# Two norms normalised in eleven steps, with the first halves of three blocks ahead of the second root

## Chip, cores and metric

The kernel runs on one core of one Trainium2 chip. The metric is device time in microseconds (us). All arithmetic is float32; a product `u @ w` is made as three matrix multiplies of rounded parts (high × high, low × high, high × low).

## What is computed

Two transformer layers on 512 tokens of width 1024: first a hybrid layer (neighbourhood attention, a gated linear attention, a gated feed-forward), then a second one (sparse attention, a convolution branch, a SwiGLU feed-forward) whose norms are modulated by a vector `c`. The two norms in question are those of the second layer:

```
def rmsnorm_2(x, g):
    y = xf * lax.rsqrt(jnp.mean(xf * xf, axis=-1, keepdims=True) + EPS) * g.astype(jnp.float32)
...
mod = c_act @ w_ada[l] + b_ada[l]
...
h = modulate(rmsnorm_2(x, norm_mix_g[l]), sh_m, sc_m)
proj = h @ w_in[l]
...
h = modulate(rmsnorm_2(x, norm_ffn_g[l]), sh_f, sc_f)
a, b = jnp.split(h @ w_ffn_in[l], 2, axis=-1)
```

## The kernel before

Activations lie feature-major: `h` is 128 partitions × 8 K-blocks (`KD = 8`) × 528 columns, of which 512 (`SEQ`) are tokens of this part. Weights come as units of 128 × 1024 through a ring of four (`RING`): a DMA loads `raw`, ScalarE (ACT) rounds it to `whi` (L1114), GpSimd (POOL) makes `wlo = raw - whi` (L401), and TensorE (PE) uses unit `n` for one output tile of 128 × 512 by 24 products (8 K-blocks × 3 parts, line L482) into the PSUM tensor `G`, which holds two tiles. Each engine runs its own instruction list, written out by hand in the order in which it stands; semaphores join them.

A norm goes like this. ACT squares the blocks of `h` (L1451, L1154); PE sums the squares over the partitions with a matrix of ones into `B4`, half 0 of the tokens into bank 0, half 1 into bank 1; ACT takes the root by a Ln and an Exp (`rstd`); then for every K-block k VectorE (DVE) makes `ub = h * gain * rstd` (L1665), ACT makes `uhi = round(ub + shift)` (L1180), and DVE makes `ulo = ub + shift - uhi` (L1674). PE waits for `ulo` of block k (`split_ready`) before it multiplies block k into the first two output tiles at once (`two_tiles`, 6 products per block); every later tile finds all blocks ready.

The two norms that the change touches:

- `"mix2"`, the norm ahead of the tiles `u2`, at 720 to 748 us of the trace. Its squares are summed by `mix2_sums(0)` and `mix2_sums(1)` (L917), each 8 matmuls of 256 columns (two records of the trace each). Between and behind them PE multiplies the vector `c` into its third and fourth modulation part, `mod_part(2, ..)` and `mod_part(3, ..)` (L903: 8 matmuls of one column, two records each).
- `"ffn2"`, the norm ahead of the tiles `ffn_in2`, at 1119 to 1136 us. The last tile of `out2` is made and added to `h` by halves (`add_residual`, L2259; `residual_tiles`); its sums by halves are L438 and L443.

Both take the root of half 0 and that of half 1 before any block is normalised: `"mix2"` in one piece of 512 columns (L1143, L1146), `"ffn2"` by halves (L1163, L1169). Both then normalise eight blocks of 512 columns in `normalise`. Ahead of the first two tiles PE runs multiplies of constants whose result is never read, `keep_running(5)` and `keep_running(8)` (L410, 256 columns, two records each). `hi_through(n)` makes ACT round all weight units up to `n`, wherever it is called.

## Time and profile before

| | us |
|---|---|
| median of 3 runs | 1505.55 |
| lowest and highest of them | 1505.48, 1507.39 |
| the profiled execution | 1505.81 |
| its span (first to last instruction) | 1504.0 |
| TensorE busy | 1473.2 (98% of the span) |
| VectorE busy | 791.5 (53%) |
| ScalarE busy | 562.2 (37%) |
| GpSimd busy | 541.5 (36%) |
| mean granted TensorE clock, share of full speed | 0.997 |

The profiled execution took 1.8 us more than its span, which lies around the first and the last instruction. The granted clock is 0.50 where TensorE runs at its lower level of 1.2 GHz and 1.00 at 2.4 GHz.

### The profile page before, as it was taken

The page shows a single profiled execution, that of the slowest core. Times are in us where ns is not written, and L with a number is a line of the kernel's source. Part 1 is how long each engine was busy: PE and PEld are TensorE (multiplying, and loading weights), DVE is VectorE, ACT ScalarE, POOL GpSimd, SP SyncE. Part 2 cuts the span into 40 slices and gives each one's busy share as a digit, 9 for nine tenths or more (in the row PEclk, how much of TensorE's full clock was granted, in tenths as well). Part 3 has the DMA queues.
Part 4 walks back from the last instruction along what each step waited for, and adds up shares of the span by engine and source line. Part 5 has one row for each costly group of instructions (what it writes and reads, how often), then busy time and mean ns, then how long its engine had stood idle before and what let it go on. Part 6 is the DMA issues. An engine that isn't in the chain of part 4 may idle for free.

```text
span 1504.0 us, 21292 instructions
## 1 busy us (share of the span) xinstructions
PE 1473.2 (98%) x8974; PEld 1258.8 (84%) x8974; DVE 791.5 (53%) x1131; ACT 562.2 (37%) x880; POOL 541.5 (36%) x229
## 2 busy tenths in 40 slices
PE   9999999999999999999999999999999999999998
PEld 8988787899999999888888767677787888888887
DVE  4823545446666666444799689862444344331113
ACT  6432434453222222322522364455434333333221
POOL 3320211223444444444144323223333444444442
PEclk9999999999999999999999999999999999999999
DMA  6210221112222224876222212212223332322332
GB/s 237 85 57 29 83 69 43 57 57 85 97 87 97 86 93 163 283 263 220 84 86 101 85 56 84 71 43 85 85 84 116 109 126 102 129 92 98 98 112 84
DMA packets 44734, 154.96 MB, mean 103 GB/s; under 512 B 4992, under 2 KB 7680, under 8 KB 44640
## 3 DMA queue, kind: packets, MB, share of 16 engines
q1 hardware_dynamic: 43984, 150.99, 29.6%
q10 hardware_dynamic: 656, 2.62, 0.5%
q8 instruction: 71, 1.16, 0.3%
q14 instruction: 23, 0.19, 0.0%
HBM read 151.36 MB, written 2.10 MB: 102 GB/s over the span
## 4 chain that ended last, share of the span: by engine, by line
PE 76%; DVE 5%; ACT 1%; issue 1%; DMA 0%; DVEq 0%; SPq 0%; ACTq 0%
PE G L482 71%; DVE scb L2135 1%; DVE small L2134 1%; PE B L996 1%; PE B L903 1%; PE B L1020 1%; PE B L968 1%; PE B L410 0%; DMA ada_in<-ada 0%; PE G L1007 0%; PE B L452 0%; PE B L443 0%; DVE S L2184 0%; DVE B L2180 0%; DVE scb L2137 0%
## 5 line engine op out<-in xcount | busy, mean ns | idle before, releaser
L401 POOL TENSOR_TENSOR wlo<-raw,whi 128x1024 fp32r<-128x1024 f32 x224 | 540.9, 2417 | 939.7 <-ACT whi L1114 939.5
L482 PE MATMUL G<-uhi,whi 128*128 128x258 f32 (+3 forms) x1896 | 528.7, 330 | 9.8 <-DVE qna L1788 1.7
L482 PE MATMUL G<-ulo,whi 128*128 128x258 f32 (+3 forms) x1896 | 516.7, 324 | 0.0
L482 PE MATMUL G<-uhi,wlo 128*128 128x258 f32 (+3 forms) x1896 | 516.0, 324 | 0.0
L482 PEld LDWEIGHTS G<-uhi,whi 128*128 128x128 f32 x1896 | 317.0, 189 | 69.4 <-issue 30.8
L1114 ACT ACTIVATE whi<-raw 128x1024 fp32r<-128x1024 f32 x226 | 238.4, 1055 | 292.0 <-DMA raw<-wstream 179.8
L482 PEld LDWEIGHTS G<-uhi,wlo 128*128 128x128 f32 x1896 | 317.7, 189 | 29.3
L482 PEld LDWEIGHTS G<-ulo,whi 128*128 128x128 f32 x1896 | 317.2, 189 | 27.5
L482 PE MATMUL G<-yhi,whi 128*128 128x512 f32 (+1 forms) x396 | 147.0, 371 | 0.0
L482 PE MATMUL G<-yhi,wlo 128*128 128x512 f32 (+1 forms) x396 | 146.3, 370 | 0.0
L482 PE MATMUL G<-ylo,whi 128*128 128x512 f32 (+1 forms) x396 | 146.3, 370 | 0.0
L2019 DVE TENSOR_TENSOR yf<-tv,tg 128x512 f32<-128x512 f32 x22 | 27.7, 1261 | 135.1 <-ACT tg L1192 135.1
L482 PEld LDWEIGHTS G<-yhi,whi 128*128 128x128 f32 x396 | 74.7, 189 | 13.5
L482 PEld LDWEIGHTS G<-ylo,whi 128*128 128x128 f32 x396 | 74.6, 188 | 13.5
L482 PEld LDWEIGHTS G<-yhi,wlo 128*128 128x128 f32 x396 | 74.6, 188 | 13.4
L2104 DVE SCALAR_TENSOR_TENSOR B<-z,vec,B 128x512 f32<-128x512 f32 x116 | 80.0, 752 | 1.1
L2247 DVE SCALAR_TENSOR_TENSOR h<-G,small,h 128x512 f32<-128x512 f32 x14 | 10.4, 750 | 117.6 <-PE G L482 117.6
L2043 DVE SCALAR_TENSOR_TENSOR B<-ada_in,small,B 128x1024 f32<-128x1024 f32 x30 | 38.7, 1289 | 44.6 <-DMA ada_in<-ada 43.2
L2021 DVE TENSOR_TENSOR ylo<-yf,yhi 128x512 fp32r<-128x512 f32 x22 | 52.4, 2381 | 16.5 <-ACT yhi L1428 16.5
L1989 DVE TENSOR_TENSOR ag<-G,rstdf 128x516 f32<-128x516 f32 x22 | 15.3, 696 | 54.2 <-PE G L482 54.2
L1689 DVE TENSOR_TENSOR rstd<-rstd,sq 128x512 f32<-128x512 f32 (+2 forms) x25 | 25.4, 1016 | 24.6 <-ACT sq L1130 24.6
L1192 ACT ACTIVATE tv<-G 128x512 f32<-128x512 f32 x22 | 13.2, 599 | 60.9 <-PE G L482 60.9
(316 smaller groups left out, 1536.7 us busy)
## 6 DMA issues: line engine op xcount, KB each, us to landing
raw<-wstream SPq DMA_DIRECT2D x226, 512.0 KB, 3.4
ada_in<-ada SPq DMA_DIRECT2D x40, 512.0 KB, 6.0
ada_late<-ada SPq DMA_DIRECT2D x8, 512.0 KB, 3.6
h<-hT SPq DMA_DIRECT2D x8, 264.0 KB, 3.6
out<-res SPq DMA_DIRECT2D x8, 256.0 KB, 2.2
biasn<-bias SPq DMA_DIRECT2D x2, 960.0 KB, 7.2
biasn<-bias ACTq DMA_DIRECT2D x2, 960.0 KB, 4.7
scan_keep<-scanm SPq DMA_DIRECT2D x1, 528.0 KB, 6.3
```

Source lines behind the costliest of these rows:

```text
L401: pool.tensor_tensor(wlo[:, i, :], raw[:, i, :], whi[:, i, :].bitcast(F32), ALU.subtract)\
L482: ins = pe.matmul(dst[:, x, 0:xw], w[:, slot, b * P:(b + 1) * P], u[:, k, off + x0:off + x0 + xw], start=(first and i == 0 and j == 0), st ...
L903: last = pe.matmul(B4[:, 2 if part < 2 else 3, KD * part + k:KD * part + k + 1], acc[:, k * P:(k + 1) * P], ones[:, 0:1], start=True, stop ...
L968: pe.matmul(B4[:, e % 4, 0:P * (b + 1)], qi2[par * 64:(par + 1) * 64, j // 2, P * b:P * (b + 1)], ki2[par * 64:(par + 1) * 64, 0:P * (b + ...
L996: last = pe.matmul(B4[:, par, 0:P * (b + 1)], q2[par * 64:(par + 1) * 64, m, P * b:P * (b + 1)], k2[par * 64:(par + 1) * 64, m, 0:P * (b + ...
L1114: act.activation(whi[:, m % RING, :], raw[:, m % RING, :], ACT.Copy).then_inc(s["unit_hi"], 1)
L1689: dve.tensor_tensor(acc[:, 0:W], sq[:, 0, 0:W] if k == 1 else acc[:, 0:W], sq[:, k % depth, 0:W], ALU.add)\
L1989: dve.tensor_tensor((av, ag)[half][:, p % 3, 0:FT].rearrange("p (x w) -> p x w", x=2), G[:, t % 2, 0:2, 0:FT // 2], rstdf[:, :].rearrange( ...
L2019: dve.tensor_tensor(y, value, tg[:, x, :], ALU.mult).then_inc(s["yf_done"], 1)
L2021: dve.tensor_tensor(ylo[:, p, :], y, yhi[:, p, :].bitcast(F32), ALU.subtract)\
L2043: ins = dve.scalar_tensor_tensor(part if k < KD - 1 else acc[:, :], block[:, :], csilu[:, k:k + 1], part, ALU.mult, ALU.add)
L2104: dve.scalar_tensor_tensor(B4[:, j, :], z, w, B4[:, j, :], ALU.mult, ALU.add).then_inc(s["tap_done"], 1)
```

## The change

1. Both norms are cut into eleven steps, `STEPS`: blocks 0, 1, 2 with token columns 0 to 255, then the same blocks with columns 256 to 511, then blocks 3 to 7 with all 512. The three first steps need only the root of half 0. DVE, ACT and PE all follow this list (`norm_step`, `low_step`, `high_step`, `two_tiles_by_steps`); in one half step PE makes 6 products of 256 columns.
2. `"mix2"` takes its root by halves too (`mix2_root`): half 0 between the squares of half 1, half 1 behind the first three `high_step`.
3. `"ffn2"`: DVE's first normalising step stands ahead of the second half of the last residual tile, and ACT's first two `high_step` ahead of the second root.
4. `mod_part(3, ..)` moves ahead of `mix2_sums(1)`.
5. `keep_running(5)` and `keep_running(8)` are left out.
6. The rounding of unit `u2 + 3` moves from between the squares to behind the sixth step.

```diff
+        EARLY = 3
+        STEPS = [(k, 0, HW) for k in range(EARLY)] + [(k, HW, HW) for k in range(EARLY)] + [(k, 0, SEQ) for k in range(EARLY, KD)]
...
+            def two_tiles_by_steps(n, t, group):
...
+                for i, (k, c0, w) in enumerate(STEPS):
+                    split_ready(group, i)
+                    for x in range(2):
+                        last = product(G[:, (t + x) % 2, 0:1, c0:c0 + w], (n + x) % RING, [(k, k)], uhi, ulo, c0, w,
+                                       first=(i == 0), last=(k == KD - 1))
...
             mod_part(2, ada_acc[2])
+            mod_part(3, ada_acc[3])
             mix2_sums(1)
-            mod_part(3, ada_acc[3])
-            keep_running(5)
-            two_tiles(U0["u2"], T0["u2"], lambda k: split_ready("mix2", k), W=SEQ)
+            two_tiles_by_steps(U0["u2"], T0["u2"], "mix2")
...
             sum_half("ffn2", 1)
-            keep_running(8)
             ffn_in("ffn_in2", "ffn2", SEQ)
...
             for k in range(KD):
                 mix2_square(1, k)
-                if k in (2, 5):
-                    hi_through(U0["u2"] + 2 + k // 5)
+                if k == 2:
+                    hi_through(U0["u2"] + 2)
+                if k == 4:
+                    mix2_root(0)
...
-            root("mix2")
             act.wait_ge(s["modv_done"], 1)
-            high("mix2", "mix2", 0, lambda k: mod[:, k:k + 1])
+            for i in range(EARLY):
+                high_step("mix2", i)
+            mix2_root(1)
+            for i in range(EARLY, len(STEPS)):
+                high_step("mix2", i)
+                if i == EARLY + 2:
+                    hi_through(U0["u2"] + 3)
...
+                    elif norm == "ffn2":
+                        high_step(norm, 1)
                     root_half(norm, half)
+                    if half == 0 and norm == "ffn2":
+                        high_step(norm, 0)
...
+            def norm_step(norm, i):
...
+                if i == 0:
+                    dve.wait_ge(s["half_step"], MIX2_ROOT + 1 if norm == "mix2" else HALF_SQUARED["ffn2"] + 2)
+                elif i == EARLY:
+                    dve.wait_ge(s["rstd_done"], NORMS[norm][0] + 1)
+                if i >= 2:
+                    dve.wait_ge(s["ulo_done"], SPLITS[norm] + i - 1)
+                dve.scalar_tensor_tensor(ub[:, i % 2, 0:w], h[:, k, META + c0:META + c0 + w], gain, rstd[:, c0:c0 + w],
+                                         ALU.mult, ALU.mult).then_inc(s["u_done"], 1)
...
+            def normalise(norm, first):
+
+                for i in range(first, len(STEPS) + 1):
+                    if i < len(STEPS):
+                        norm_step(norm, i)
+                    if i >= 1:
+                        low_step(norm, i - 1)
...
                     else:
+                        if norm == "ffn2":
+                            norm_step(norm, 0)
                         dve.wait_ge(s["unit_used"], U0[name] + per * KD)
```

How the instructions stand on PE around the norm `"mix2"`, before (L917 the sums of squares, L903 the modulation parts, L410 the constants, L482 the products into the two tiles):

```order
L917 MATMUL B<-sqh,ones 128x256 [waits sqh_done] x8
L903 MATMUL B<-ones,ada_acc_115 128x1 [waits ada_used]
L903 MATMUL B<-ones,ada_acc_115 128x1 x7
L917 MATMUL B<-sqh,ones 128x256 [waits sq_done] x8
L903 MATMUL B<-ones,ada_acc_116 128x1 [waits ada_used]
L903 MATMUL B<-ones,ada_acc_116 128x1 x7
L410 MATMUL B<-vec,ones 128x256 x5
L482 MATMUL G<-uhi,whi 128x512 [waits evac_done,unit_split,ulo_done]
L482 MATMUL G<-ulo,whi 128x512
L482 MATMUL G<-uhi,wlo 128x512
```

and now (L938 the sums, L924 the modulation parts, L487 the products):

```order
L938 MATMUL B<-sqh,ones 128x256 [waits sqh_done] x8
L924 MATMUL B<-ones,ada_acc_115 128x1 [waits ada_used]
L924 MATMUL B<-ones,ada_acc_115 128x1 x7
L924 MATMUL B<-ones,ada_acc_116 128x1 [waits ada_used]
L924 MATMUL B<-ones,ada_acc_116 128x1 x7
L938 MATMUL B<-sqh,ones 128x256 [waits sq_done] x8
L487 MATMUL G<-uhi,whi 128x256 [waits evac_done,unit_split,ulo_done]
L487 MATMUL G<-ulo,whi 128x256
L487 MATMUL G<-uhi,wlo 128x256
L487 MATMUL G<-uhi,whi 128x256
L487 MATMUL G<-ulo,whi 128x256
L487 MATMUL G<-uhi,wlo 128x256
L487 MATMUL G<-uhi,whi 128x256 [waits ulo_done]
```

Both modulation parts now stand between the two sums, no constants follow, and the first products are 256 columns wide.

On ACT at the same norm, before (L1451 squares, L1114 roundings of weights, L1143 and L1146 the root, L1180 the high parts):

```order
L1451 ACTIVATE sqh<-h 128x256 [waits h_done] x3
L1114 ACTIVATE whi<-raw 128x1024 [waits unit_in3]
L1451 ACTIVATE sqh<-h 128x256 [waits h_done] x3
L1114 ACTIVATE whi<-raw 128x1024 [waits unit_in0]
L1451 ACTIVATE sqh<-h 128x256 [waits h_done] x2
L1483 DMA dtab<-consts 128x896
L1484 DMA caus<-consts 128x128
L1143 ACTIVATE rstd_156<-B,vec 128x512 [waits sq_used]
L1146 ACTIVATE rstd_156<-rstd_156 128x512 [waits ln_done]
L1180 ACTIVATE uhi<-ub_155,small 128x512 [waits u_done,modv_done]
L1180 ACTIVATE uhi<-ub_155,small 128x512 [waits u_done] x7
```

and now (L1476 squares, L1133 roundings, L1201 and L1207 a half root, L1194 the high parts):

```order
L1476 ACTIVATE sqh<-h 128x256 [waits h_done] x2
L1201 ACTIVATE rstd_156<-B,vec 128x256 [waits sq_used]
L1207 ACTIVATE rstd_156<-rstd_156 128x256 [waits half_step]
L1476 ACTIVATE sqh<-h 128x256 [waits h_done] x3
L1510 DMA dtab<-consts 128x896
L1511 DMA caus<-consts 128x128
L1194 ACTIVATE uhi<-ub_155,small 128x256 [waits u_done,modv_done]
L1194 ACTIVATE uhi<-ub_155,small 128x256 [waits u_done] x2
L1201 ACTIVATE rstd_156<-B,vec 128x256 [waits sq_used]
L1207 ACTIVATE rstd_156<-rstd_156 128x256 [waits ln_done]
L1194 ACTIVATE uhi<-ub_155,small 128x256 [waits u_done] x3
L1133 ACTIVATE whi<-raw 128x1024 [waits unit_in0]
L1194 ACTIVATE uhi<-ub_155,small 128x512 [waits u_done] x5
```

The root of half 0 stands behind the fifth square, three high parts stand ahead of the root of half 1, and one rounding of weights stands between the sixth and the seventh high part.

On DVE at the norm `"ffn2"`, before (L2259 the residual of the last tile by halves, L1665 normalising, L1674 low parts):

```order
L2259 SCALAR_TENSOR_TENSOR h<-G,small,h 128x256 [waits unit_used]
L1665 SCALAR_TENSOR_TENSOR ub_109<-h,small,rstd_110 128x512 [waits half_step,rstd_done,h_done]
L1665 SCALAR_TENSOR_TENSOR ub_109<-h,small,rstd_110 128x512
L1674 SCALAR_TENSOR_TENSOR ulo<-ub_109,small,uhi 128x512 [waits uhi_done]
L1665 SCALAR_TENSOR_TENSOR ub_109<-h,small,rstd_110 128x512 [waits ulo_done]
L1674 SCALAR_TENSOR_TENSOR ulo<-ub_109,small,uhi 128x512 [waits uhi_done]
```

and now (L2303 the residual, L1701 normalising, L1709 low parts):

```order
L2303 SCALAR_TENSOR_TENSOR h<-G,small,h 128x256 [waits tile_half]
L1701 SCALAR_TENSOR_TENSOR ub_109<-h,small,rstd_110 128x256 [waits half_step]
L2303 SCALAR_TENSOR_TENSOR h<-G,small,h 128x256 [waits unit_used]
L1701 SCALAR_TENSOR_TENSOR ub_109<-h,small,rstd_110 128x256 [waits h_done]
L1709 SCALAR_TENSOR_TENSOR ulo<-ub_109,small,uhi 128x256 [waits uhi_done]
L1701 SCALAR_TENSOR_TENSOR ub_109<-h,small,rstd_110 128x256 [waits ulo_done]
L1709 SCALAR_TENSOR_TENSOR ulo<-ub_109,small,uhi 128x256 [waits uhi_done]
L1701 SCALAR_TENSOR_TENSOR ub_109<-h,small,rstd_110 128x256 [waits ulo_done,rstd_done]
L1709 SCALAR_TENSOR_TENSOR ulo<-ub_109,small,uhi 128x256 [waits uhi_done]
L1701 SCALAR_TENSOR_TENSOR ub_109<-h,small,rstd_110 128x256 [waits ulo_done]
```

One normalising step stands ahead of the second residual half, and the fourth (the first of a second half) is the one that waits for the second root; the low part of the third step is queued behind it. From there DVE stands at `"mix2"` as it does here.

## Rows read from the trace of the kernel before

**Rows 1.** The page: TensorE's line of part 1 and part 4's shares by engine

```profile
PE 1473.2 (98%) x8974; PEld 1258.8 (84%) x8974; DVE 791.5 (53%) x1131; ACT 562.2 (37%) x880; POOL 541.5 (36%) x229
...
PE 76%; DVE 5%; ACT 1%; issue 1%; DMA 0%; DVEq 0%; SPq 0%; ACTq 0%
```

**Rows 2.** Timeline of PE, norm "mix2" (start us, length us, engine, line, what)

```profile
721.29 3.62 PE L917 MATMUL B<-sqh,ones 128*128 128x256 f32 x16
724.74 1.84 PE L903 MATMUL B<-ones,ada_acc 128*128 128x1 f32 x16
726.45 2.84 PE L917 MATMUL B<-sqh,ones 128*128 128x256 f32 x12
729.61 1.13 PE L917 MATMUL B<-sqh,ones 128*128 128x256 f32 x4 [0.33 <-ACT sqh L1451]
730.58 1.84 PE L903 MATMUL B<-ones,ada_acc 128*128 128x1 f32 x16
732.28 4.09 PE L410 MATMUL B<-vec,ones 128*128 128x256 f32 x10
736.02 0.58 PE L482 MATMUL G<-uhi,whi 128*128 128x512 f32 x1
...
745.94 0.39 PE L482 MATMUL G<-uhi,whi 128*128 128x512 f32 x1
```

**Rows 3.** Timeline of ACT, norm "mix2": last squares and the root

```profile
729.47 0.40 ACT L1451 ACTIVATE sqh<-h 128x256 f32<-128x256 f32 x1
730.78 0.69 ACT L1143 ACTIVATE rstd<-B,vec 128x512 f32<-128x512 f32 x1 [0.92 <-PE B L917]
```

**Rows 4.** Timeline of DVE, norm "mix2": last residual, normalising, low parts

```profile
728.29 0.75 DVE L2080 TENSOR_TENSOR h<-h,G 128x256 f32<-128x256 f32 x2
732.16 1.42 DVE L1665 SCALAR_TENSOR_TENSOR ub<-h,small,rstd 128x512 f32<-128x512 f32 x2 [3.13 <-ACT rstd L1146]
733.77 0.75 DVE L1674 SCALAR_TENSOR_TENSOR ulo<-ub,small,uhi 128x512 fp32r<-128x512 f32 x1 [0.19 <-ACT uhi L1180]
...
742.47 1.63 DVE L1674 SCALAR_TENSOR_TENSOR ulo<-ub,small,uhi 128x512 fp32r<-128x512 f32 x2
```

**Rows 5.** Stretches of 1 us (busy us by engine, then PEclk, DMA share, GB/s)

```profile
732.00:733.00 1.00, 1.00 (x6) 0.90 (x6) 0.84 (x2) 0.13 (x1) 0.00 (x0) 0.78 0.03 7
733.00:734.00 1.00, 1.00 (x4) 0.80 (x3) 0.81 (x2) 0.99 (x2) 0.00 (x0) 0.50 0.00 0
...
736.00:737.00 1.00, 1.00 (x6) 0.84 (x5) 1.00 (x2) 0.27 (x2) 0.00 (x0) 1.00 0.00 0
```

**Rows 6.** Timeline of PE, norm "ffn2"

```profile
1120.52 3.62 PE L410 MATMUL B<-vec,ones 128*128 128x256 f32 x16
...
1132.83 0.45 PE L482 MATMUL G<-uhi,whi 128*128 128x512 f32 x1
...
1134.29 0.39 PE L482 MATMUL G<-uhi,whi 128*128 128x512 f32 x1
```

**Rows 7.** Timeline of ACT, norm "ffn2": the second root

```profile
1120.72 0.47 ACT L1163 ACTIVATE rstd<-B,vec 128x256 f32<-128x256 f32 x1 [0.79 <-PE B L443]
1121.23 0.42 ACT L1169 ACTIVATE rstd<-rstd 128x256 f32<-128x256 f32 x1
```

**Rows 8.** Timeline of DVE, norm "ffn2"

```profile
1119.00 0.48 DVE L2259 SCALAR_TENSOR_TENSOR h<-G,small,h 128x256 f32<-128x256 f32 x1 [2.68 <-PE G L482]
1121.73 1.42 DVE L1665 SCALAR_TENSOR_TENSOR ub<-h,small,rstd 128x512 f32<-128x512 f32 x2 [2.25 <-ACT rstd L1169]
...
1131.98 1.63 DVE L1674 SCALAR_TENSOR_TENSOR ulo<-ub,small,uhi 128x512 fp32r<-128x512 f32 x2
```

**Rows 9.** Timeline of PE: products of 256 columns, second and last of 54

```profile
713.38 0.28 PE L482 MATMUL G<-ylo,whi 128*128 128x256 f32 x1
...
719.55 0.28 PE L482 MATMUL G<-yhi,wlo 128*128 128x256 f32 x1
```

**Rows 10.** The page, part 5: ScalarE's roundings of weights

```profile
L1114 ACT ACTIVATE whi<-raw 128x1024 fp32r<-128x1024 f32 x226 | 238.4, 1055 | 292.0 <-DMA raw<-wstream 179.8
```

More of the change, by code:

```diff
@@ L302, in build @@
         HW = SEQ // 2
-        HALF_SQUARED = {"mix_post": 2, "ffn_post": 6, "ffn2": 9, "final": 12}
-        SPLITS = {"mix_pre": 0, "mix": 8, "ffn_pre": 16, "mix2": 24, "ffn2": 32}
+        HALF_SQUARED = {"mix_post": 2, "ffn_post": 6, "ffn2": 11, "final": 14}
+        MIX2_ROOT = 9
+        EARLY = 3
+        STEPS = [(k, 0, HW) for k in range(EARLY)] + [(k, HW, HW) for k in range(EARLY)] + [(k, 0, SEQ) for k in range(EARLY, KD)]
+        SPLITS = {"mix_pre": 0, "mix": 8, "ffn_pre": 16, "mix2": 24, "ffn2": 24 + len(STEPS)}
         GLA_FIRST = (4, 5, 6, 7, 0, 1, 2, 3)
@@ L512, in _ @@
             keep_running(11, warm, warm)
+            def two_tiles_by_steps(n, t, group):
+                for x in range(2):
+                    unit_ready(n + x)
+                    tile_free(t + x)
+                for i, (k, c0, w) in enumerate(STEPS):
+                    split_ready(group, i)
+                    for x in range(2):
+                        last = product(G[:, (t + x) % 2, 0:1, c0:c0 + w], (n + x) % RING, [(k, k)], uhi, ulo, c0, w,
+                                       first=(i == 0), last=(k == KD - 1))
+                        if k == KD - 1:
+                            last.then_inc(s["unit_used"], 1)
             two_tiles(U0["z"], T0["z"], lambda k: split_ready("mix_pre", k))
@@ L1134, in root @@
                 r, W = NORMS[norm]
-                nh, hw = norm_halves(W) if norm != "mix2" else (2, HW)
+                nh, hw = norm_halves(W)
                 rstd = scratch(norm)[2]
@@ L1138, in root @@
                     act.wait_ge(s["ss_ps"], ADDED.index(norm) + 1)
-                elif norm == "mix2":
-                    act.wait_ge(s["sq_used"], KD + 2)
                 else:
@@ L1170, in root_half, with high_step, mix2_root @@
                     .then_inc(s["half_step" if half == 0 else "rstd_done"], 1)
-            def high(group, norm, off, shift=None):
-                W = NORMS[norm][1]
-                for k in range(KD):
-                    act.wait_ge(s["u_done"], KD * {"mix2": 0, "ffn2": 1}[norm] + k + 1)
-                    if shift is None:
-                        ins = act.activation(uhi[:, k, off:off + W], scratch(norm)[1][:, k % 2, 0:W], ACT.Copy)
-                    else:
-                        ins = act.activation(uhi[:, k, off:off + W], scratch(norm)[1][:, k % 2, 0:W], ACT.Identity,
-                                             bias=shift(k))
-                    ins.then_inc(s["uhi_done"], 1)
+            def high_step(norm, i):
+                k, c0, w = STEPS[i]
+                shift = mod[:, k:k + 1] if norm == "mix2" else mod[:, 24 + k:25 + k]
+                act.wait_ge(s["u_done"], len(STEPS) * {"mix2": 0, "ffn2": 1}[norm] + i + 1)
+                act.activation(uhi[:, k, c0:c0 + w], scratch(norm)[1][:, i % 2, 0:w], ACT.Identity, bias=shift)\
+                    .then_inc(s["uhi_done"], 1)
+            def mix2_root(half):
+                rstd = rstd4[:, HW * half:HW * half + HW]
+                act.wait_ge(s["sq_used"], KD + half + 1)
+                act.activation(rstd, B4[:, half, 0:HW], ACT.Ln, bias=v("eps"), scale=1.0 / D)\
+                    .then_inc(s["half_step" if half == 0 else "ln_done"], 1)
+                if half == 0:
+                    act.wait_ge(s["half_step"], MIX2_ROOT)
+                else:
+                    act.wait_ge(s["ln_done"], NORMS["mix2"][0] + 1)
+                act.activation(rstd, rstd, ACT.Exp, scale=-0.5).then_inc(s["half_step" if half == 0 else "rstd_done"], 1)
             def tile_ready(n):
@@ L1628, in residual_tiles @@
                         hi_through(U0[name] + per * KD + RING - 2)
+                    elif norm == "ffn2":
+                        high_step(norm, 1)
                     root_half(norm, half)
+                    if half == 0 and norm == "ffn2":
+                        high_step(norm, 0)
             residual_tiles("out2", 1, "ffn2")
-            high("ffn2", "ffn2", 0, lambda k: mod[:, 24 + k:25 + k])
+            for i in range(2, len(STEPS)):
+                high_step("ffn2", i)
             for p in range(JF):
@@ new lines, in norm_step @@
+            def norm_step(norm, i):
+                k, c0, w = STEPS[i]
+                _sq, ub, rstd = scratch(norm)
+                gain = gm2[:, k:k + 1] if norm == "mix2" else gf2[:, k:k + 1]
+                if i == 0:
[6 more added lines that the diff above has]
+                                         ALU.mult, ALU.mult).then_inc(s["u_done"], 1)
@@ L2081, in _ @@
                            .then_inc(added, 1)
-            normalise("mix2", "mix2", 0, META, lambda k: gm2[:, k:k + 1], lambda k: mod[:, k:k + 1])
+            normalise("mix2", 0)
             link(dve.memset(z2[:, :, 0:CONV_W - 1], 0.0))
```

38 lines of the change are left out of this document (12 added, 26 removed).

## Prediction

> **What bounds the kernel now.** I read the page first, then the timelines of PE, DVE and ACT at the two norms, then the granted clock in short stretches. TensorE is busy for 98% of the span and holds 76% of the chain that ended last, DVE 5% [rows 1]. So only time in which PE is held up at the two norms is to be had; work on ACT, DVE or POOL counts through that alone.
>
> At "ffn2" PE is held by DVE. The constants end at 1120.52 + 3.62 = 1124.14; the products of block 6 start at 1132.83, those of block 7 at 1134.29 [rows 6]. DVE normalises from 1121.73; its last two low parts start at 1131.98 and end at 1133.61 [rows 8]. The first of these (block 6) ends 0.75 later, at 1132.73 (length of one: rows 4), and PE starts on it 0.10 later. From one step's low part to the next DVE takes 1.45: six steps from 733.77 to 742.47 [rows 4], and PE follows at that pace, as its own six products need a little less.
>
> At "mix2" PE is held by its constants. The first low part is ready at 733.77 + 0.75 = 734.52 [rows 4], yet the products start at 736.02 [rows 2]. The ten records of constants take 736.02 - 732.28 = 3.74, or 0.374 each [rows 2]; at "ffn2" sixteen of the same kind take 3.62, or 0.226 each [rows 6]. The granted clock says why: 0.78 in the stretch from 732, 0.50 from 733, and 1.00 again from 736 [rows 5]. It fell some 2 us into a stretch in which PE had waited 0.33, made four sum records and then sixteen one-column multiplies [rows 2]. From 736.02 on PE runs behind DVE and never catches up: block 7 starts at 745.94 [rows 2], DVE has finished at 742.47 + 1.63 = 744.10 [rows 4].
>
> **The change part by part.**
>
> *Half steps on DVE.* One 512-wide operation takes 0.75 [rows 4], one 256-wide of the same kind 0.48 [rows 8], so 0.27 less; a half step costs 1.45 - 2 × 0.27 = 0.91. The second of a pair starts 1.42 - 0.75 = 0.67 behind the first at 512 columns [rows 4], 0.40 at 256.
>
> Let t be the moment at which the second root lets DVE go. Before, block 0 is normalised at t, its low part starts at t + 1.6 (732.16 to 733.77), and that of block 6 six steps later: ready at t + 11.0 (1121.73 to 1132.73). After, the three first-half normalisings are already done at t. What is left is three second halves: the seventh normalising (block 3, wide) starts at t + 3 × 0.91 = t + 2.73. The low part ahead of it in the queue starts at + 0.67 and lasts 0.48, which makes t + 3.88; with 0.03 between them (what is left of the pace, 1.45 - 0.67 - 0.75) block 4 starts at t + 3.91, blocks 5, 6, 7 at t + 5.36, 6.81, 8.26. The low part of block 6 starts 0.67 behind block 7's normalising and ends at t + 9.68. So block 6 is ready 11.0 - 9.68 = 1.32 sooner against the same root. Only this much, because the third low part is queued behind the step that waits for the second root, and only two half steps reach PE before it.
>
> *"ffn2".* t does not move. The added normalising step ahead of the second residual needs the first half root, which ACT ends well before 1119.00, and it delays DVE by next to nothing, since that residual waited 2.68 for PE [rows 8]. ACT's two high parts lie ahead of the Ln at 1120.72, for which ACT had waited 0.79 [rows 7]. The constants go, but they held PE for nothing: block 0 was ready at t + 1.6 + 0.75 = 1124.08, and they ended at 1124.14. **Gain 1.32.**
>
> *"mix2", the move of `mod_part(3)`.* Before, the second sums start at 726.45 and their last record ends at 729.61 + 1.13 = 730.74, after a wait of 0.33 for a square; the Ln starts at 730.78 [rows 2, 3]. After, both modulation parts run from 724.74 on, 1.71 each (726.45 - 724.74), so the sums start at 728.16 and sixteen records end 3.62 later as the first sixteen did [rows 2], at 731.78. ACT's squares were done at 729.47 + 0.40 = 729.87 [rows 3] and are not later now: the half root put in between costs 0.9 (0.47 + 0.42, [rows 7]), but a rounding of 1.055 [rows 10] that stood there has moved away. Thus PE's sums end the wait, 1.04 later than before. From the Ln to DVE's start the half root takes 1121.73 - 1120.72 = 1.01 [rows 7, 8], where the whole one took 732.16 - 730.78 = 1.38 [rows 3, 4]. So t = 731.78 + 0.04 + 1.01 = 732.83. DVE ends its residual at 729.04 [rows 4], in time for the three first halves.
>
> *"mix2", the products.* Block 6 ready at 732.83 + 9.68 = 742.51, PE on it at 742.61, on block 7 another 1.46 later as at "ffn2" (1132.83 to 1134.29, [rows 6]): 744.07 against 745.94. That is 1.87 gained, if the clock stays up.
>
> *The clock.* It will not, I think. Before, sixteen one-column records behind a thin stretch were enough for 0.50 [rows 2, 5]. After, thirty-two of them stand in a row, 3.42 us in which PE's array does next to nothing, and the sums follow. I place the low stretch on the sums. Before it lasted from about 732.6 to 736.0, some 3.4 us [rows 5]. At the low level PE does 0.226 / 0.374 = 0.60 of its work, so 3.4 us lose 3.4 × 0.40 = 1.35. This moves t, since the second root waits for the sums, and all behind it. Bounds: no loss if the clock holds; 16 × (0.374 - 0.226) = 2.37 if all sixteen records run low. I take 1.35, the length of the one low stretch at this place in the trace. **Gain 1.87 - 1.35 = 0.52.**
>
> The Trainium skill (TensorE: Matmul & The Clock Gate, Part 1) says that the throttled state is the default and that array activity releases it; by that rule it speaks against both moving the one-column multiplies together and dropping the constants. The rows agree for the first: the fall came behind such multiplies.
>
> *Halved products.* 256-wide ones start every (719.55 - 713.38) / 52 = 0.119 [rows 9], so a half step of six takes 0.71 against DVE's 0.91; hidden, and the 36 of them cost 0.1 more than 18 wide ones only where PE is late, which it isn't before the wide steps. The rounding moved behind the sixth step takes 1.055 of ACT [rows 10] in a place where two low parts are still queued on DVE; it starts after block 2's last high part, some 0.5 behind t + 1.82 + 0.48, and ends at about t + 3.8, when block 3 has been normalised for 0.3. The seventh high part (0.7 long, about the 0.75 of DVE's) is then ready at t + 4.5, and its low part is due at t + 3.91 + 0.67 = t + 4.58. Unit u2 + 3 is wanted only after a whole further tile. If ACT slips there, up to 0.3 is lost.
>
> **Sum.** 1505.81 (profiled) - 1.32 - 0.52 = 1503.97. The median of the runs lies 0.26 under the profiled execution, so 1503.7.
>
> **Rivals.**
> - *The clock holds* over the sums, or falls where PE waits anyway. For it: the constants' low stretch came only in one place of two. Against: twice as many one-column multiplies. Both gains in full: 1505.55 - 1.32 - 1.87 = 1502.4.
> - *The low clock eats more*: all sixteen sum records low, so "mix2" loses 0.50 and "ffn2" alone gains, or a new half-step wait takes most of it: 1505.55 - 1.32 + 0.50 = 1504.7. For it: the idle of PE between half steps (0.2 in each 0.91) follows straight on. A change that does nothing at all, 1505.5, belongs here.
> - *Slower*: the waits between half steps, without constants, keep the clock low through the five wide steps at both norms. 60 products, each 0.232 (a sixth of 1.39, the pace from 736.02 to 745.94, [rows 2]), take 0.374 / 0.226 = 1.65 times as long: 0.151 × 60 = 9.1, so about 1512.8. It decides from some 30 such products at the low level. Against: in a half step PE is busy 0.71 of 0.91, and the one low stretch ended while PE was simply kept busy [rows 5].
>
> **How the numbers follow.** A measurement tells about 0.2% (3.0 us) from no change, so faster means under 1502.5 and slower over 1508.6. Forecast 0.48, clock holds 0.25, eats more 0.22, slower 0.05. The range takes the first three, from 1502.2 (clock holds, 0.2 of luck in PE's short issue gaps) to 1505.3; the slower case and part of the no-gain end stay outside. Under 1502.5 lies a little over half of the second rival, 0.15, and another 0.09 for waits of PE that I have valued too low: 0.24. Slower 0.05, the rest 0.71.
>
> **What would show it.** Right, if in the changed trace the second sums of "mix2" (L938) start about 3.4 behind the first ones' end and take 4.5 to 5.5 instead of 3.6 with a granted clock near 0.5; if block 7's wide products start about 0.5 sooner at "mix2" and, against the end of the sums, 1.3 sooner at "ffn2"; if DVE's half steps come every 0.9. Wrong, if the sums run at full clock, if the clock falls inside the steps, if a rounding or a high part on ACT ends a wait of DVE, or if the gain of 0.5 at "mix2" is given back at the softmax further on, where PE waits for DVE.

## The result, and the profile after

| | before | changed |
|---|---|---|
| median of 17 runs each, one chip, us | 1504.65 | 1509.19 |
| lowest and highest | 1501.80, 1508.71 | 1506.29, 1512.13 |
| ratio, 95% interval | | 1.0029 [1.0023, 1.0036] |
| profiled execution, its span | 1505.81, 1504.0 | 1510.77, 1509.0 |
| mean granted clock in it | 0.997 | 0.994 |

The change makes the kernel slower by 0.29% (4.4 us by that ratio, 4.5 between the medians), where I had forecast 1.8 us less. The page of the changed kernel, parts 1 and 4, beside [rows 1]:

```profile
PE 1472.5 (98%) x8984; PEld 1258.4 (83%) x8984; DVE 799.6 (53%) x1143; ACT 563.7 (37%) x888; POOL 541.7 (36%) x229
...
PE 75%; DVE 6%; ACT 1%; issue 1%; DMA 1%; DVEq 0%; SPq 0%; ACTq 0%
```

TensorE is busy for 0.7 us less than before in a span 5 us longer, and DVE's part of the chain has grown from 5% to 6%: PE is idle for longer, although its 26 records of constants (4.09 + 3.62 us) are gone from the busy time. To find where, I cut both executions at the same events of PE, each taken at the start of its record:

| stretch (us) | before | changed | difference |
|---|---|---|---|
| start of the span to the first sum of `"mix2"` | 721.29 | 721.51 | +0.22 |
| to the first product of the third `u2` tile ("mix2" below) | 26.29 | 29.70 | +3.41 |
| to the last product of `out2` | 371.10 | 372.54 | +1.44 |
| to the first product of the third `ffn_in2` tile ("ffn2" below) | 17.24 | 17.15 | -0.09 |
| to the end | 368.08 | 368.11 | +0.03 |

The loss is in "mix2"; the gain of "ffn2" did not come; and 1.44 lies between the two. The timeline of PE in the changed kernel (columns as in [rows 2]), "mix2" and then "ffn2":

```profile
721.51 3.62 PE L938 MATMUL B<-sqh,ones 128*128 128x256 f32 x16
724.96 3.63 PE L924 MATMUL B<-ones,ada_acc 128*128 128x1 f32 x32
728.45 5.39 PE L938 MATMUL B<-sqh,ones 128*128 128x256 f32 x16
...
735.77 0.39 PE L487 MATMUL G<-uhi,whi 128*128 128x256 f32 x1 [0.51 <-DVE ulo L1709]
...
742.34 0.78 PE L487 MATMUL G<-uhi,whi 128*128 128x512 f32 x1 [2.58 <-DVE ulo L1709]
742.92 0.63 PE L487 MATMUL G<-ulo,whi 128*128 128x512 f32 x1
...
1126.31 0.70 PE L448 MATMUL B<-sq,ones 128*128 128x256 f32 x2 [1.85 <-ACT sq L1171]
...
1133.41 0.50 PE L487 MATMUL G<-uhi,whi 128*128 128x512 f32 x1 [0.47 <-DVE ulo L1709]
```

Two things are new. The second sums take 5.39 where the first, the same sixteen records, take 3.62. And ahead of the first wide step PE waits 2.58 for a low part at "mix2", but 0.47 for the same one at "ffn2". The timeline of DVE shows what it was doing:

```profile
734.83 0.48 DVE L1701 SCALAR_TENSOR_TENSOR ub<-h,small,rstd 128x256 f32<-128x256 f32 x1 [2.68 <-ACT rstd L1207]
...
737.58 0.75 DVE L1701 SCALAR_TENSOR_TENSOR ub<-h,small,rstd 128x512 f32<-128x512 f32 x1
...
738.76 2.86 DVE L1701 SCALAR_TENSOR_TENSOR ub<-h,small,rstd 128x512 f32<-128x512 f32 x1
741.55 0.74 DVE L1709 SCALAR_TENSOR_TENSOR ulo<-ub,small,uhi 128x512 fp32r<-128x512 f32 x1
...
1123.62 1.79 DVE L1701 SCALAR_TENSOR_TENSOR ub<-h,small,rstd 128x256 f32<-128x256 f32 x1 [2.57 <-ACT rstd L1186]
1125.33 0.47 DVE L2303 SCALAR_TENSOR_TENSOR h<-G,small,h 128x256 f32<-128x256 f32 x1
```

DVE was not waiting: one normalising operation took 2.86 instead of 0.75, and the early one of "ffn2" 1.79 instead of 0.48. The timeline of ACT at "mix2", and then that of GpSimd at both places:

```profile
737.60 1.04 ACT L1133 ACTIVATE whi<-raw 128x1024 fp32r<-128x1024 f32 x1
738.55 0.71 ACT L1194 ACTIVATE uhi<-ub,small 128x512 fp32r<-128x512 f32 x1
```

```profile
738.72 2.36 POOL L406 TENSOR_TENSOR wlo<-raw,whi 128x1024 fp32r<-128x1024 f32 x1 [9.35 <-ACT whi L1133]
...
1122.75 2.38 POOL L406 TENSOR_TENSOR wlo<-raw,whi 128x1024 fp32r<-128x1024 f32 x1 [4.09 <-ACT whi L1133]
```

Both long operations begin inside one of GpSimd's subtractions (738.72 to 741.08; 1122.75 to 1125.13) and end shortly behind it: DVE's 738.76 + 2.86 = 741.62, 1123.62 + 1.79 = 1125.41. The subtraction is what follows the rounding on ACT that the change moved behind the sixth step. At "ffn2" the rounding is where it was, but DVE's first step now stands under its subtraction. The residual half behind it starts 1.3 late, and PE's last sum waits 1.85, against 0.59 ahead of the same record at 1119.99 before.

The stretches of 1 us of the changed kernel (columns as in [rows 5]):

```profile
730.00:731.00 1.00, 1.00 (x4) 0.79 (x3) 0.30 (x2) 0.79 (x2) 0.00 (x0) 0.50 0.71 125
...
743.00:744.00 1.00, 1.00 (x4) 0.81 (x3) 0.96 (x3) 0.72 (x1) 0.00 (x0) 0.50 0.00 0
...
975.00:976.00 1.00, 1.00 (x4) 0.71 (x4) 0.97 (x2) 0.70 (x4) 0.00 (x0) 0.50 0.00 0
```

Between 700 and 1200 us three low stretches, each 3.4 us long, begin at 728.7 (on the second sums), 742.4 (behind the wait of 2.58, on the wide products: they start 0.43 apart instead of 0.23) and 974.5 (in the softmax, behind a wait for DVE). Before, there was one, at 732.6. (Each of the two executions has one more ahead of 700 us, at 12 in the changed kernel and at 268 before; they belong to the first row of the table.)

### The profile page after: what moved, and what is told of

Read it like the earlier page. It is cut to its first block, busy times and chain, and to the rows that moved or that the text cites. A ratio compares the mean times of both kernels' runs of the same rounds, so it can differ in the third digit from the quotient of the medians.

```text
span 1509.0 us, 21333 instructions
## 1 busy us (share of the span) xinstructions
PE 1472.5 (98%) x8984; PEld 1258.4 (83%) x8984; DVE 799.6 (53%) x1143; ACT 563.7 (37%) x888; POOL 541.7 (36%) x229
## 4 chain that ended last, share of the span: by engine, by line
PE 75%; DVE 6%; ACT 1%; issue 1%; DMA 1%; DVEq 0%; SPq 0%; ACTq 0%
PE G L487 70%; DVE scb L2177 1%; DVE small L2176 1%; PE B L924 1%; DVE ub L1701 1%; PE B L938 1%; PE B L1016 1%; PE B L1040 1%; PE B L988 1%; PE G L1027 0%; PE B L457 0%; DMA ada_in<-ada 0%; DVE ulo L1709 0%; DVE S L2226 0%; DVE B L2222 0%
## 5 line engine op out<-in xcount | busy, mean ns | idle before, releaser
L487 PE MATMUL G<-uhi,whi 128*128 128x258 f32 (+4 forms) x1908 | 532.8, 330 | 14.9 <-DVE ulo L1709 4.3
L487 PE MATMUL G<-ulo,whi 128*128 128x258 f32 (+4 forms) x1908 | 520.0, 324 | 0.0
L487 PE MATMUL G<-uhi,wlo 128*128 128x258 f32 (+4 forms) x1908 | 519.0, 323 | 0.0
L487 PEld LDWEIGHTS G<-uhi,whi 128*128 128x128 f32 x1908 | 320.2, 190 | 75.3 <-issue 30.4
L487 PEld LDWEIGHTS G<-uhi,wlo 128*128 128x128 f32 x1908 | 320.9, 190 | 29.1
L1133 ACT ACTIVATE whi<-raw 128x1024 fp32r<-128x1024 f32 x226 | 238.2, 1055 | 284.2 <-DMA raw<-wstream 171.9
L487 PEld LDWEIGHTS G<-ulo,whi 128*128 128x128 f32 x1908 | 320.2, 189 | 27.4
L487 PE MATMUL G<-yhi,whi 128*128 128x512 f32 (+1 forms) x396 | 146.9, 371 | 0.0
L487 PE MATMUL G<-yhi,wlo 128*128 128x512 f32 (+1 forms) x396 | 146.3, 369 | 0.0
L487 PE MATMUL G<-ylo,whi 128*128 128x512 f32 (+1 forms) x396 | 146.3, 369 | 0.0
L487 PEld LDWEIGHTS G<-yhi,wlo 128*128 128x128 f32 x396 | 74.6, 188 | 13.6
L487 PEld LDWEIGHTS G<-ylo,whi 128*128 128x128 f32 x396 | 74.6, 188 | 13.5
L487 PEld LDWEIGHTS G<-yhi,whi 128*128 128x128 f32 x396 | 74.6, 188 | 13.5
L1731 DVE TENSOR_TENSOR rstd<-rstd,sq 128x512 f32<-128x512 f32 (+2 forms) x25 | 28.7, 1149 | 24.6 <-ACT sq L1149 24.6
```

The source lines that it names most:

```text
L487: ins = pe.matmul(dst[:, x, 0:xw], w[:, slot, b * P:(b + 1) * P], u[:, k, off + x0:off + x0 + xw], start=(first and i == 0 and j == 0), st ...
L1133: act.activation(whi[:, m % RING, :], raw[:, m % RING, :], ACT.Copy).then_inc(s["unit_hi"], 1)
L1731: dve.tensor_tensor(acc[:, 0:W], sq[:, 0, 0:W] if k == 1 else acc[:, 0:W], sq[:, k % depth, 0:W], ALU.add)\
```

## The experiments

Stretches are always those of the table above, read from each kernel's profiled execution. Ratios are to the kernel before on the same chip.

| kernel | median us (before) | ratio, 95% interval | "mix2" | "ffn2" | between |
|---|---|---|---|---|---|
| before, again | 1505.22 | one execution | 26.29 | 17.22 | 371.02 |
| changed, again | 1510.91 | one execution | 29.71 | 17.40 | 371.10 |
| e1 rounding at the end | 1506.92 (1504.88) | 1.0012 [1.0003, 1.0021] | 26.22 | 17.27 | 372.68 |
| e2 part 3 back | 1508.03 (1504.88) | 1.0015 [1.0006, 1.0024] | 26.65 | 17.26 | 371.08 |
| e3 "ffn2" rounding early | 1508.35 (1504.88) | 1.0026 [1.0016, 1.0036] | 29.70 | 16.04 | 372.04 |
| e4 = e1 + e2 + e3 | 1504.69 (1504.88) | 0.9996 [0.9987, 1.0005] | 24.53 | 16.02 | 372.14 |
| e5 = e1 + e2 + late "ffn2" rounding | 1503.31 (1505.48) | 0.9985 [0.9976, 0.9994] | 24.54 | 16.28 | 371.01 |
| e6 = e5 + constants | 1503.82 (1505.01) | 0.9992 [0.9983, 1.0001] | 24.54 | 16.75 | 371.05 |
| b1 before + part 3 moved | 1506.77 (1505.48) | 1.0010 [1.0001, 1.0018] | 28.01 | 17.23 | 371.02 |
| b2 before + rounding in the norm | 1506.23 (1505.48) | 1.0005 [0.9997, 1.0014] | 26.71 | 17.25 | 371.00 |
| b3 before, no constants | 1509.02 (1505.48) | 1.0029 [1.0016, 1.0042] | 27.03 | 19.54 | 372.54 |
| c1 changed + constants | 1510.87 (1505.01) | 1.0036 [1.0023, 1.0050] | 29.71 | 19.81 | 371.11 |

Three medians lie outside what was expected below: e4 (1504.69 against 1502 to 1504.5), b3 (1509.02 against 1506 to 1508) and c1 (1510.87 against 1508 to 1510). The stretches are those of one execution each, and that one is not always typical: e2's is the fastest of its eleven executions, e6's the slowest of twelve.

**e1: the rounding of `u2 + 3` behind the last step.** My theory: this rounding's subtraction stretches DVE's operation. Rival: the operation is slow for a reason of its own, or the low clock alone makes the loss.

```
-                if i == EARLY + 2:
+                if i == len(STEPS) - 1:
                     hi_through(U0["u2"] + 3)
```

> The changed kernel, with the rounding of unit u2+3 moved from behind the sixth step to behind the eleventh, so that GpSimd's subtraction (2.36 us) starts when VectorE has finished the norm. Theory P (VectorE's normalising operation stands still while GpSimd subtracts): the 2.86 us operation in the norm mix2 falls back to 0.75, low parts of blocks 3 to 7 come every 1.45, the first wide product follows the last half step within 0.9 us instead of 2.6, the low stretch of the clock inside the wide steps goes with the stall; 2.1 to 3.5 us less than the changed kernel, so about 1506 to 1507 where that has 1509. Theory C (the lost time is the lower clock alone, from thin half steps without constants): the operation keeps its 2.86 or the time stays within 0.5 us of 1509.

The timeline of e1, DVE, PE and POOL:

```profile
739.25 0.75 DVE L1701 SCALAR_TENSOR_TENSOR ub<-h,small,rstd 128x512 f32<-128x512 f32 x1
740.72 0.50 PE L487 MATMUL G<-uhi,whi 128*128 128x512 f32 x1 [0.47 <-DVE ulo L1709]
746.14 2.38 POOL L406 TENSOR_TENSOR wlo<-raw,whi 128x1024 fp32r<-128x1024 f32 x1 [16.30 <-ACT whi L1133]
```

With the subtraction gone to 746.14 the same operation takes 0.75 and PE waits 0.47. "mix2" falls by 3.48: 2.11 for the operation, and 1.37 because the low stretch at 742 is gone too. The collision is shown, and the median falls with it, from 1509.19 to 1506.92.

**e2: `mod_part(3)` back behind the second sums.** It tests the price of the low clock on the sums.

```
-            mod_part(3, ada_acc[3])
             mix2_sums(1)
+            mod_part(3, ada_acc[3])
```

> The changed kernel, with the fourth modulation part back behind the second sums. Theory M (32 one-column multiplies in a row bring the low clock onto the sums): the sixteen sum records take 3.0 to 3.7 instead of 5.4, the second root of mix2 comes 1.0 (order alone) to 2.8 us earlier, and the kernel is 1 to 2.8 us faster than the changed one: 1506.5 to 1508. If the move costs only its order: 1.0. Theory C: the clock falls later, in the half steps, and the gain is under 0.5.

The timeline of e2, PE's second sums, DVE's long operation and PE's first wide product:

```profile
725.89 3.89 PE L938 MATMUL B<-sqh,ones 128*128 128x256 f32 x16
...
736.30 2.87 DVE L1701 SCALAR_TENSOR_TENSOR ub<-h,small,rstd 128x512 f32<-128x512 f32 x1
...
739.88 0.51 PE L487 MATMUL G<-uhi,whi 128*128 128x512 f32 x1 [2.59 <-DVE ulo L1709]
```

The sums run at full speed (3.89, a short wait for a square in it), the collision stays, and PE waits 2.59 for it, yet no low stretch follows. The low stretch at 742 stands in all four profiled executions that have both the collision and the low sums (both of the changed kernel, e3 and c1), where it costs 1.37; with either taken away it is not there in e1 and e2. For e2 that is weak evidence: its profiled execution took 1505.61 at a mean clock of 0.997, the median execution 1508.03 at 0.995, so others may have had the stretch. The median is 1.2 below that of the changed kernel, inside the 1 to 2.8 expected.

**e3: the "ffn2" rounding ahead of the wait for the last residual's first half**, so that its subtraction is over before DVE's first step. (The call further down stays; it finds the unit rounded.)

```
                     if half == 0:
+                        if norm == "ffn2":
+                            hi_through(U0[name] + per * KD + RING - 2)
                         act.wait_ge(s["h_half"], KD + HALVED.index(norm) - 1)
```

> The changed kernel, with the rounding of the unit ahead of the norm ffn2 moved from behind the first half square to ahead of it, so that GpSimd's subtraction starts about 1.5 us earlier and ends before VectorE's first normalising step. Theory P: that step takes 0.48 instead of 1.79, the second residual half is no longer 1.3 late, PE's wait ahead of the last sum falls from 1.85 to 0.6, 1.3 us less in all: about 1507.9. Theory C: no change of more than 0.3.

The timeline of e3, DVE:

```profile
1122.28 0.68 DVE L1703 SCALAR_TENSOR_TENSOR ub<-h,small,rstd 128x256 f32<-128x256 f32 x1 [3.25 <-ACT rstd L1186]
```

1.79 has become 0.68 (the subtraction runs from 1120.30 to 1122.68 and still covers 0.4 of the step) and "ffn2" is 1.11 shorter than in the changed kernel; but "between" is 0.94 longer than in an execution without a softmax low stretch, so the time hardly moves. e4 shows where.

**e4: the three together.**

> All three edits together: late rounding at mix2, fourth part back, early rounding at ffn2. If P and M hold and add up: 4.5 to 7.5 us less than the changed kernel, 1502 to 1504.5, and below the kernel before (1504.65) by up to 2.5 us. If the lost time is the missing constants: still 1507 or more.

The timeline of e4, PE's second sums of "mix2", then at "ffn2" ACT's early rounding and PE's first half sum of the last block's squares:

```profile
726.75 3.89 PE L938 MATMUL B<-sqh,ones 128*128 128x256 f32 x16
...
1115.00 1.06 ACT L1133 ACTIVATE whi<-raw 128x1024 fp32r<-128x1024 f32 x1 [1.27 <-DMA raw<-wstream]
...
1116.42 0.70 PE L448 MATMUL B<-sq,ones 128*128 128x256 f32 x2 [0.84 <-ACT sq L1171]
```

The early rounding waits 1.27 for its weights, the square is queued behind it, and PE waits 0.84 for the square. "Between" is 1.04 longer than before by it. This is what e3 and e4 give back. "mix2" is 24.53: 29.70 less 1.69 (low sums), 2.12 (collision) and 1.36 (the low stretch seen only with both).

**e5: both roundings behind the eleventh step**, part 3 back.

```
-                    if half == 0:
+                    if half == 0 and norm != "ffn2":
                         hi_through(U0[name] + per * KD + RING - 2)
...
                 high_step("ffn2", i)
+            hi_through(U0["out2"] + KD + RING - 2)
```

> The changed kernel with the fourth modulation part back, the rounding of u2+3 behind the eleventh step, and the rounding ahead of the norm ffn2 behind its eleventh step too (instead of early, which made ScalarE wait 1.27 for the load and PE 0.84 for a square). Theory P says that VectorE's first step at ffn2 takes 0.48, and PE no longer waits ahead of the last 12 products: about 1.0 less than the version with the early rounding (1504.7), so 1503.7, or 1.2 below the kernel before. If the late rounding comes too late for the third tile, PE waits for GpSimd there and the gain is gone.

The timeline of e5, "ffn2": DVE's first step, PE's last sum, and PE's first product of the third tile:

```profile
1117.02 0.48 DVE L1702 SCALAR_TENSOR_TENSOR ub<-h,small,rstd 128x256 f32<-128x256 f32 x1 [2.27 <-ACT rstd L1186]
...
1118.46 0.70 PE L448 MATMUL B<-sq,ones 128*128 128x256 f32 x2 [0.59 <-ACT sq L1171]
...
1133.43 0.50 PE L487 MATMUL G<-uhi,whi 128*128 128x512 f32 x1 [0.46 <-POOL wlo L406]
```

Nothing collides and no square is late; only the third tile waits 0.46 for its `wlo`. e5 is faster than the kernel before by 0.15%, 2.2 us, where its stretches give 1.75 + 0.96 = 2.71. How much of this is due to the half steps is taken up below.

**b1: the kernel before with `mod_part(3)` ahead of the second sums.**

```
-            mix2_sums(1)
             mod_part(3, ada_acc[3])
+            mix2_sums(1)
             keep_running(5)
```

> The kernel before with one edit: the fourth modulation part ahead of the second sums. Theory M: the second root comes 1.0 later by the order and 1.8 more when the clock falls on the sums; the constants then run at full clock and hide nothing: 1.0 to 2.8 slower than before, 1505.9 to 1507.7. Rival: before, the low clock on the constants cost as much, so the move only shifts it: within 0.5 of before.

The timeline of b1, PE:

```profile
727.82 5.39 PE L917 MATMUL B<-sqh,ones 128*128 128x256 f32 x16
733.04 2.32 PE L410 MATMUL B<-vec,ones 128*128 128x256 f32 x10
...
737.13 0.48 PE L482 MATMUL G<-uhi,whi 128*128 128x512 f32 x1 [1.76 <-DVE ulo L1674]
```

The sums take 5.39 as in the changed kernel, so these come from the move alone, and the low stretch leaves the constants (2.32 now for ten). DVE starts 2.88 later against the first sum (13.75 behind it, before 10.87): 1.77 by the clock and 1.11 by the order. "mix2" is 1.72 longer, because PE no longer runs behind DVE and makes up 1.17: its third tile starts 2.32 behind DVE's last low part, where before it was 3.48. The move is a loss by itself.

**b2: the kernel before with the rounding of `u2 + 3` behind the third high part.**

```
                     ins.then_inc(s["uhi_done"], 1)
+                    if norm == "mix2" and k == 2:
+                        hi_through(U0["u2"] + 3)
...
-                if k in (2, 5):
-                    hi_through(U0["u2"] + 2 + k // 5)
+                if k == 2:
+                    hi_through(U0["u2"] + 2)
```

> The kernel before with one edit: the rounding of unit u2+3 behind the third high part of the norm mix2. Theory P: GpSimd's subtraction starts inside the norm, one VectorE normalising or low operation of 0.75 takes 2.5 to 2.9, all later low parts come 2.1 later, PE waits there: 0.4 to 2.1 slower (up to 1.8 of it was slack while PE ran behind its constants). Rival: VectorE's operations stay at 0.75 and the time stays.

The timeline of b2, POOL, DVE and PE:

```profile
736.48 2.56 POOL L401 TENSOR_TENSOR wlo<-raw,whi 128x1024 fp32r<-128x1024 f32 x1 [7.53 <-ACT whi L1114]
736.84 2.75 DVE L1667 SCALAR_TENSOR_TENSOR ub<-h,small,rstd 128x512 f32<-128x512 f32 x1
740.31 0.50 PE L482 MATMUL G<-uhi,whi 128*128 128x512 f32 x1 [1.79 <-DVE ulo L1676]
```

The collision appears in the kernel before as well, without half steps. It delays DVE by 2.0, but "mix2" by 0.42 only. With one rounding less between the squares the sums end 0.41 sooner, which leaves 1.59; and of that PE makes up 1.17, because the clock holds on the constants here and the third tile starts 2.31 behind DVE's last low part instead of 3.48. The time, +0.05%, is within its uncertainty.

**b3: the kernel before without constants** (both `keep_running` calls left out).

> The kernel before without the constants of both norms (5 and 8 matmuls). By the timelines the first products of mix2 start when block 0 is ready, up to 1.5 sooner where the constants ran at the low clock and 0.1 sooner where they didn't; at ffn2 nothing. If the constants are what keeps the clock up (theory C), a low stretch falls on the first wide products of one norm or both instead and costs 1.4 to 1.8 each: 1506 to 1508. If they are idle work: 1503.9 to 1504.9.

The timeline of b3, PE, at both norms:

```profile
734.09 0.77 PE L482 MATMUL G<-uhi,whi 128*128 128x512 f32 x1 [2.24 <-DVE ulo L1672]
734.66 0.63 PE L482 MATMUL G<-ulo,whi 128*128 128x512 f32 x1
735.08 0.63 PE L482 MATMUL G<-uhi,wlo 128*128 128x512 f32 x1
...
1125.78 0.76 PE L482 MATMUL G<-uhi,whi 128*128 128x512 f32 x1 [3.49 <-DVE ulo L1672]
1126.34 0.63 PE L482 MATMUL G<-ulo,whi 128*128 128x512 f32 x1
```

With 512-wide steps the constants are worth 4.4 us by the ratio (3.5 between the medians): without them PE idles 2.24 and 3.49, and a low stretch begins inside each of these waits (at 732.1 and 1124.6), lasts 6.8 us, twice as long as the others here, and falls on the wide products (735.08 - 734.66, 0.42 to 0.43 apart, against 0.232).

**e6: e5 with the constants; c1: the changed kernel with them.**

```
+            keep_running(5)
             two_tiles_by_steps(U0["u2"], T0["u2"], "mix2")
...
+            keep_running(8)
             ffn_in("ffn_in2", "ffn2", SEQ)
```

> The mended version (part back, both roundings late) with the constants of both norms put back (5 and 8 matmuls). If the half steps keep PE busy enough by themselves, the constants only hold it up: at mix2 they end 2.3 after the modulation part, about when the third half step is ready (0 to 0.3 lost), at ffn2 they take 3.6 from the last sum on and push three half steps back, which PE partly makes up (0.3 to 1.2 lost): 0.3 to 1.5 slower than without them (1503.3). If they still guard the clock: 0.5 or more faster than without.

> The changed kernel with the constants of both norms put back and nothing else. Removing them from the kernel before cost 3.5 us by low stretches on the products. If they are the loss here too: 1506 or less where the changed kernel has 1509.2. If the loss is the stalls of VectorE behind GpSimd and the low clock on the sums: at most 1.5 less, because the low stretch on the wide products at mix2 came after a wait of 2.6 that constants ahead of the first step don't cover; or the same, 1508 to 1510.

In e6 "mix2" is the same to 0.01 and "ffn2" 0.47 longer, and its ratio can't be told from that of e5: with half steps the constants bring nothing. In c1 the low stretch at 742 stays, and a further one falls on "ffn2"'s constants; the timeline of c1, PE:

```profile
1123.86 0.70 PE L448 MATMUL B<-sq,ones 128*128 128x256 f32 x2 [1.96 <-ACT sq L1173]
1124.39 5.30 PE L415 MATMUL B<-vec,ones 128*128 128x256 f32 x16
```

Sixteen constants take 5.30 instead of 3.62, behind the wait that the collision makes. So leaving out the constants is not what made the changed kernel slow: with them its ratio is 1.0036, without them 1.0029.

**Both kernels once more**, for what recurs from one execution to the next.

> The kernel before, looked at once more: where its low stretches of the clock lie. If they are fixed in the program, again about 268 and 732 us. If they depend on how the chip's timing falls on a thin stretch, they move or are absent, and the products of mix2 then start near 734.6 instead of 736.0, with the third u2 tile 1.4 to 1.8 sooner after the first sum.

> The changed kernel, looked at once more. VectorE's 2.86 and 1.79 us operations and the 5.4 us of the second sums should stand again (they follow from the order of the program); the low stretches near 742 and 974 may move or be absent.

"mix2" comes out the same to 0.01 in both, and in the kernel before the low stretches stand again near 268 and 732. The softmax stretch does not recur: 371.10 for the changed kernel this time, against 372.54, with no low stretch near 974. In its place one falls on the half steps of "ffn2"; the changed kernel's second execution by stretches of 1 us:

```profile
1127.00:1128.00 1.00, 1.00 (x6) 1.00 (x6) 0.58 (x2) 0.81 (x3) 0.00 (x0) 0.50 0.00 0
1128.00:1129.00 1.00, 1.00 (x7) 1.00 (x6) 0.88 (x2) 0.85 (x3) 0.00 (x0) 0.50 0.00 0
```

It begins at 1126.7, behind the wait for the late residual half (1.95 this time). The half-step products start 0.21 apart instead of 0.12, but "ffn2" is only 0.25 longer (17.40): by the first wide step PE waits for DVE again, 0.48. e1 has one there too, at 1125.05, with 17.27. Of the fourteen profiled executions of this study three have the low stretch at the softmax: the changed kernel's first, e1 and b3.

## Why the prediction was wrong

**The step that failed** is the moved rounding: "takes 1.055 of ACT [rows 10] in a place where two low parts are still queued on DVE ... If ACT slips there, up to 0.3 is lost". ACT did what I said: the rounding ended at 738.64, or t + 3.81 with t = 734.83, against my t + 3.8. But a rounding releases GpSimd, and I followed the queue of ACT only. The subtraction started 0.08 later, and 0.04 behind it DVE began its next normalising operation: 2.11 lost (e1, b2), and with it the low stretch on the wide products, 1.37 (e1). The same at "ffn2", where I wrote that the early step "delays DVE by next to nothing, since that residual waited 2.68 for PE": it was delayed by 1.3, which eats the 1.32 that the half steps gain there (e4 and e5, where DVE's step is held up by 0.2 or not at all: "ffn2" 16.02 and 16.28).

The trace of before held the evidence. Its timelines of POOL and DVE:

```profile
1117.80 2.37 POOL L401 TENSOR_TENSOR wlo<-raw,whi 128x1024 fp32r<-128x1024 f32 x1 [3.87 <-ACT whi L1114]
...
1136.80 2.40 POOL L401 TENSOR_TENSOR wlo<-raw,whi 128x1024 fp32r<-128x1024 f32 x1 [16.64 <-ACT whi L1114]
```

```profile
1137.31 2.44 DVE L2019 TENSOR_TENSOR yf<-tv,tg 128x512 f32<-128x512 f32 x1 [3.70 <-ACT tg L1192]
...
1147.96 0.69 DVE L2019 TENSOR_TENSOR yf<-tv,tg 128x512 f32<-128x512 f32 x1 [5.03 <-ACT tg L1192]
```

The same operation takes 0.69, and 2.44 under a subtraction. And the first row says where a step of DVE put in behind the first half root (ACT's Exp, 1118.12 + 0.42 = 1118.54) would land: inside 1117.80 to 1120.17.

The Trainium skill (SBUF — State Buffer, Who interferes with whom) has the rule: DVE and GpSimd share a pair of ports, which whoever issues first holds for the whole instruction while the other is blocked, and a DVE instruction with two inputs in SBUF contends with a GpSimd instruction that reads SBUF. The traces agree: `ub = h * gain * rstd` reads two tensors in SBUF and ends 0.55 behind the subtraction at 512 columns (changed kernel and b2) and 0.28 behind it at 256 ("ffn2"). By the same rule a DVE instruction with at most one such input doesn't contend, and the trace of before agrees: the 116 operations L2104, which read `B` in PSUM, take 0.75 each, both the 66 that overlap a subtraction and the 50 that don't.

**The clock on the sums** was right in place and kind, and mis-sized: 1.35 forecast, 5.39 - 3.62 = 1.77 measured, and the failing term is "0.226 / 0.374 = 0.60 of its work". The 0.374 was a mean over ten constants of which the first ran at full clock, and the 0.226 carries the tail of the last record. From start to start a record takes (724.96 - 721.51) / 16 = 0.216 at full clock. At the low level eight of the sum records start 0.427 apart, twice that, so the stretch costs 8 × 0.211 = 1.69, and 0.08 at its edge. With the measured 1.77, e1's "mix2" is predicted to 0.03: 26.29 - 1.87 + 1.77 = 26.19, against 26.22.

**The order of `mod_part(3)`** I priced at 1.04 in t apart from the clock. In the kernel before it costs that (1.11, b1). With the half steps it would have cost nothing at full clock, though no run shows this directly: in e4, where the sums end at 726.75 + 3.89 = 730.64, 9.04 behind the first sum, t is still 11.63 behind it, because ACT's high parts of the first half steps stand ahead of the second root. My t of 732.83 was 11.54 behind 721.29, so the number was right within 0.1 by luck, through a bound that I hadn't named.

**The half steps** came at the pace that I forecast: 0.48 and 0.75 each, 0.91 apart (734.83, 735.75, 736.66 in the changed kernel), and e4 is 26.29 - 24.53 = 1.76 shorter at "mix2" (1.87 forecast) and 1.22 at "ffn2" (1.32 forecast). But at "mix2" most of the 1.76 isn't theirs. DVE ends the norm only 0.59 sooner than before (22.22 behind the first sum against 22.81), since t is 0.77 later; the other 1.17 is PE's lag behind DVE, which the low stretch on the constants had made and which is gone with it. It is gone in b2 too, which has no half steps: take the collision's 2.0 off b2's 26.71, and the kernel before with its rounding merely out of the squares would need 24.71, 0.18 more than e4. That is an estimate; no run has that kernel. At "ffn2" the gain is DVE's own, as forecast.

**The rivals.** My slower rival had the low clock on the wide steps at both norms, by thin half steps. On wide steps it came at one, behind a wait of 2.58, over some eight products instead of the sixty of that rival. On half steps it came at "ffn2" in two executions (the changed kernel's second, e1), behind a wait of 1.95 that the collision makes, for 0.25 at most. In the profiled executions of e4, e5 and e6, with the same half steps and hardly a collision, the clock holds at both norms. So its mechanism fell and its sign stood; the fall of the clock inside the steps I had named as a sign of error. That the gain would be given back at the softmax, which I had named as another, is part of this one profiled execution (1.44) and not of the next.

**The sum.** Forecast for "mix2" -0.52, measured +3.41: the difference of 3.93 is 0.42 (sums) + 2.11 (collision) + 1.37 (low stretch behind it) + 0.03. "ffn2": -1.32 forecast, -0.09 measured. Together 5.2; with the +1.44 and +0.22 of this execution's other stretches the forecast of 1503.97 becomes 1510.8.

**Open** is what decides whether the softmax gets a low stretch: PE idles there behind DVE in both kernels, in all executions, and the clock falls in some. No experiment varied that place. Open too is how often each low stretch comes. Within each kernel the slower executions have the lower mean clock (of the 17 of the changed kernel 1506.29 at 0.997, 1512.13 at 0.992), and some kernels are slower than the stretches of their profiled execution say: e2 is 2.3 slower than before by its ratio where they give 0.4, e4 0.6 faster where they give 1.9. One or two traces per kernel don't settle that.

## What to carry to other kernels

An operation that is moved moves what it releases: follow a rounding, a copy or a cast through its semaphore to the next engine, and lay that engine's busy time over the queue it shares hardware with. In these traces a GpSimd pass over SBUF holds up a DVE operation with two SBUF inputs that starts behind it until the pass is over, so such passes belong where DVE is idle or reads PSUM. And a long wait of TensorE, like those of 2.24 to 3.49 us here, can cost more than itself: in the changed kernel the low stretch behind it took another 1.4 from products that had nothing to do with the wait (but e2, after 2.59, had none). Before a gain is put down to a new order, see whether it came with a low stretch that went: 1.17 of the 1.76 at "mix2" did.
